# Moving three selection rounds and the sums of the samples' dilated logits on VectorE, in a one-layer hybrid decoder step

**Profile.** How to read it: one execution, slowest core, us unless ns; L and a number is a source line. 1 busy time by engine, 2 the same in 40 slices (tenths; PEclk the granted TensorE clock), 3 DMA queues, 4 the chain that set the end, 5 groups by cost and what they waited for, 6 DMA issues and landing times. The chain is left out here.

```text
span 2105.9 us, 35868 instructions
## 1 busy us (share of the span) xinstructions
PE 1978.7 (94%) x13917; PEld 1812.2 (86%) x13917; DVE 1281.8 (61%) x2450; ACT 708.7 (34%) x1444; POOL 688.4 (33%) x783
## 2 busy tenths in 40 slices
PE   6999899999898997998799989899999999999997
PEld 6878798999897796554499987899999999999997
DVE  5049999999881254543465244787676676643535
ACT  5233222111122464443322145643232232432523
POOL 5786657577891032553300210300010100301000
PEclk9999999999999998999799999899999999999999
DMA  5022132245764733210374112134545532635334
GB/s 175 24 86 78 64 94 81 88 140 171 255 200 154 244 99 90 59 46 1 119 219 137 40 43 70 32 124 139 186 146 165 166 116 87 218 98 175 119 91 138
DMA packets 203405, 251.39 MB, mean 119 GB/s; under 512 B 29028, under 2 KB 183812, under 8 KB 202724
## 3 DMA queue, kind: packets, MB, share of 16 engines
q1 hardware_dynamic: 170516, 167.24, 26.5%
q0 software_dynamic: 9680, 55.22, 7.4%
q10 hardware_dynamic: 23040, 26.63, 3.5%
HBM read 202.36 MB, written 74.00 MB: 131 GB/s over the span
## 5 line engine op out<-in xcount | busy, mean ns | idle before, releaser
L983 PE MATMUL pz<-w_hi,n_hi 128*128 128x384 f32 (+2 forms) x720 | 246.3, 342 | 0.8 <-POOL w_lo L737 0.3
L983 PE MATMUL pz<-w_hi,n_lo 128*128 128x384 f32 (+2 forms) x720 | 240.3, 334 | 0.0
L983 PE MATMUL pz<-w_lo,n_hi 128*128 128x384 f32 (+2 forms) x720 | 240.0, 333 | 0.0
L890 DVE MATCH_REPLACE8 sel<-m,sel 128x1024 f32<-128x1024 f32 (+4 forms) x224 | 205.9, 926 | 0.0
L887 DVE MAX8 m<-sel 128x8 f32<-128x1024 f32 (+4 forms) x224 | 198.0, 929 | 0.2
L3744 PE MATMUL p_c<-n_t_hi,blk 128*128 128x264 f32 x1120 | 192.4, 286 | 1.8 <-DVE blk L3461 1.8
L3744 PEld LDWEIGHTS p_c<-n_t_hi,blk 128*128 128x128 f32 x1120 | 160.1, 190 | 2.0 <-issue 2.0
L983 PEld LDWEIGHTS pz<-w_hi,n_hi 128*128 128x128 f32 x720 | 138.4, 192 | 16.7 <-issue 14.9
L3744 PE MATMUL p_c<-mix_hi,blk 128*128 128x264 f32 x816 | 141.2, 285 | 0.0
L983 PEld LDWEIGHTS pz<-w_hi,n_lo 128*128 128x128 f32 x720 | 138.7, 193 | 0.0
L983 PEld LDWEIGHTS pz<-w_lo,n_hi 128*128 128x128 f32 x720 | 138.6, 192 | 0.0
(11 more groups left out here) (505 smaller groups left out, 5111.2 us busy)
## 6 DMA issues: line engine op xcount, KB each, us to landing
shared<-in_w_in SPq DMA_DIRECT2D x26, 768.0 KB, 4.7
blk_raw<-in_w_ffn_in SPq DMA_DIRECT2D x72, 256.0 KB, 3.0
relu<-z_qb SPq DMA_DIRECT2D x24, 512.0 KB, 5.2
blk_raw<-in_w_ffn_out SPq DMA_DIRECT2D x58, 192.0 KB, 2.4
z_b<-z ACTq DMA_DIRECT2D x48, 192.0 KB, 1.9
gates<-z ACTq DMA_DIRECT2D x48, 176.0 KB, 3.1
gate<-gates SPq DMA_DIRECT2D x24, 352.0 KB, 3.4
out_new_win_sample<-in_cache_win_kv POOLq DMA_DIRECT2D x8, 1016.0 KB, 5.6
```

Source lines behind the costliest of these rows:

```text
L890: dve.match_replace(out=sel[0:r, o:o + n], in_to_replace=m8[0:r, u, :], in_values=sel[0:r, o:o + n], imm_value=PICKED).then_inc(s_rep, 1)
L983: m = pe.matmul(out, tokens(a, k, i), b[:, n % 2, k, 0:w], start=(k == 0 and p == 0), stop=(k == KC - 1 and p == 2))
```

**Starting point.**

| what | us |
|---|---|
| median of three runs | 2096.66 |
| the profiled execution, its own time | 2107.78 |
| its span | 2105.9 |
| TensorE busy in the span | 1978.7 (94%) |
| VectorE busy in the span | 1281.8 (61%) |
| GpSimd busy in the span | 688.4 (33%) |
| TensorE turns the logits (line 1102), start | 636.2 |
| VectorE's softmax (lines 932 to 953), start of first and of last instruction | 637.02 and 647.38 |

**Computes.**

```python
z = rms_norm(h, g) @ w_in_l          # one projection for all heads, and two gates
# mixer A: a score for every query and key, the 256 best keys of each query are attended
dots = jnp.einsum('bqhd,bsd->bqhs', qi, ki)
sc = jnp.einsum('bqh,bqhs->bqs', wi * IDX_SCALE, jax.nn.relu(dots))
_, sel = lax.top_k(sc, topk)         # topk = 256
# mixer B for the samples: 3 dilated windows, keys from a cache and the new tokens
s = jnp.einsum('bqhd,bqkhd->bqhk', q, kv_sel[:, :, :, 0]) * ATTN_SCALE
p = jnp.exp(s - logsumexp(s)); o = jnp.einsum('bqhk,bqkhd->bqhd', p, kv_sel[:, :, :, 1])
```

**Modification.** Three of the 16 rounds of tiles 7 and 6 that stood behind a weighing each are now done after the last weighing. The sums of the dilated logits, which stood behind the last 24 rounds of the last series, now stand behind rounds 23, 25, 27, 29 and 31 of tiles 5 and 4 (the first five) and behind rounds 0 to 18 of the last series (the other 19). The product of the new queries with the head mask follows the sum of unit 12 instead of unit 6.

```diff
+UNSHARED = (15, 18, 21)
+LOGIT_ROUNDS = (23, 25, 27, 29, 31)
...
+                def logit(u):
+
+                    g, b = WIN_UNITS[u]
+                    w = WIN_KEYS[g]
+                    dve.wait_ge(s_quart, u + 1)
+                    dve.tensor_reduce(logit_t[0:w, g, b * 16:b * 16 + 16], q_near[0:w, u % 3, :].rearrange("p (r e) -> p r e", e=HD)[:, :, 0:16],
+                                      AX, ALU.add).then_inc(s_logit, 1)
+                    if u == 12:
+                        dve.wait_ge(s_new, 16 * 11)
+                        for h in range(BH):
+                            q = dve.tensor_scalar(q_exp[:, :, h, :], q_near_row[:, :, :], hmask[:, AKV + h:AKV + h + 1], None, ALU.mult)
+                        q.then_inc(s_qexp, 1)
...
+                rounds = 0
                 for p in range(EARLY, len(PAIRS)):
                     weigh(p)
-                    best((7, 6), p - EARLY)
-                for rnd in range(len(PAIRS) - EARLY, ROUNDS):
+                    if p not in UNSHARED:
+                        best((7, 6), rounds)
+                        rounds += 1
+                for rnd in range(rounds, ROUNDS):
                     best((7, 6), rnd)
                 for rnd in range(ROUNDS):
                     best((5, 4), rnd)
+                    if rnd in LOGIT_ROUNDS:
+                        logit(LOGIT_ROUNDS.index(rnd))
                 dve.wait_ge(s_scs, 3)
                 new = sel[0:NS, SEL_OFF["s"] + PAST:SEL_OFF["s"] + NKS]
                 chain(dve.tensor_tensor(new, new, new_idx[:, :], ALU.add))
-                for rnd in range(ROUNDS - len(WIN_UNITS)):
+                for rnd in range(ROUNDS):
                     best(("s", 3, 2), rnd)
-                for u, (g, b) in enumerate(WIN_UNITS):
-                    best(("s", 3, 2), ROUNDS - len(WIN_UNITS) + u)
...
+                    if rnd + len(LOGIT_ROUNDS) < len(WIN_UNITS):
+                        logit(rnd + len(LOGIT_ROUNDS))
 
                 dve.wait_ge(s_lt, 1)
```

**Forecast.** The prediction took TensorE to bound the stretch: 2096.7 us, less 8 us of relu waits, plus 50 us of standing for a late softmax, gave 2139 us. It predicted 2138 us, 8 in 10 between 2124 and 2150.

**After the run.** Run time went up by 2.0%.

The kernel takes 2141.94 us after the change (median of four runs, 2137.95 to 2143.86), against 2096.89 us before it (four runs): 1.0205 times as long, 95% interval 1.0185 to 1.0224, that is 39 to 47 us more. The profiled execution after took 2143.86 us with a span of 2142.0 us.

The account below looks back on a forecast made before the run.

Parts of the forecast that it names:

- The place where VectorE's work counts: Whole stretch: TensorE sets the time, so a change on VectorE counts only where TensorE waits for VectorE.
- The start of the softmax: Behind the last series on VectorE: softmax starts at about 687 instead of 637 us, after 13 rounds of 4.64 us.
- The softmax itself: On VectorE behind the last rounds: from its start at about 687 us to probabilities ready at about 692 us.
- The wait of TensorE: At the probabilities: TensorE gets there at about 640 us and stands for some 50 us, ScalarE with it.
- The stand before the first sum: VectorE, done with round 23 at about 431 us, stands about 48 us until the first product at 479 us.
- The gain from the weighings: TensorE's 8.4 us of waits for ScalarE's relu behind 222 us mostly go away: about 8 us gained.
- The sum: Total time: 2096.7 us less 8 us gained plus 50 us lost gives 2139 us.
- The few us that were to come back in transfers: During TensorE's stall at the probabilities: transfers landing then may give back a few us.
- The way to the other side: Behind the last sum: if the rounds didn't delay the softmax, only the 8 us stay, 2088 us; no separate chance.

**Why the prediction was right.**

The main cause of the 45 us (2096.89 to 2141.94 us): the change puts 13 selection rounds between the last sum of the logits and the softmax. They take 60.6 us (620.04 to 680.61 us of the trace), and TensorE, which used to find the probabilities ready, stands for 54.0 us before it can turn them. With the same kernel and only the softmax put ahead of the last 11 rounds, the time fell from 2141.94 to 2083.43 us. This is shown, not only argued.

- **The place where VectorE's work counts.** The prediction took TensorE for the engine that sets the time and counted a shift on VectorE only where TensorE waits for it. That held: with the softmax ahead, VectorE's selection ended at about 686 us, 4 us later than with the change, and the time was still the shortest of all.
- **The start of the softmax.** It was forecast at about 687 us: the last product at 625, 13 rounds of 4.64 us, then the tail of the selection. It came at 681.84 us. The rounds were right (60.6 us against 60). The last product ended at 619.8 us, 5 us earlier than forecast. The prediction moved it by the 8 us of the weighings alone and left out that the sums, standing earlier themselves, free the query buffers earlier: with the sums moved alone it ended at 628.6 us instead of 633.6, with the three rounds moved alone at 625.1, as forecast. Before the change GpSimd waited 7.3 us for loads in this stretch, after it not at all.
- **The softmax itself.** The prediction gave it 5 us without saying why, although it had taken 10 us before (637.02 to 647.38). It took 5.3 us (681.84 to 687.10, start of its last instruction), since VectorE waited 1.80 us instead of 6.88 for the exponentials of ScalarE, which had stood idle for 55.0 us. The number was right, the reason wasn't given.
- **The wait of TensorE.** Forecast 50 us, measured 54.0. TensorE got to the probabilities at 633.4 us (687.4 - 54.0) and not at 640, and they were ready 5 us earlier than forecast. Getting there earlier only made the wait longer. In all three kernels with 13 rounds behind the last sum, the probabilities were turned 67.6 us behind the last product.
- **The stand before the first sum.** Forecast 48 us, measured 48.38, with both of its ends 3 to 4 us earlier than forecast. The prediction told it as the beginning of the loss. By itself it costs nothing: with all sums put into the last series the first stand was 16.0 us, the waits of VectorE for products added up to the same 65.9 us (66.3 with the change), and the time was 2138.26 us, as with the change; with the softmax ahead the stand was 47.7 us and the time 2083.43 us.
- **The gain from the weighings.** Forecast 8 us. The waits for the relu went from 8.4 us to none behind 222 us; the granted clock of 1.00 instead of 0.96 over these 43 us is worth another 1.7 us by an estimate (0.04 x 43). TensorE's gate steps began 11.2 us earlier (466.2 instead of 477.4). Of the times it was 9.4 us: 2151.38 us with the sums moved alone, 2141.94 with both. It reaches the end through GpSimd, whose last product came 8.8 us earlier (619.8 instead of 628.6), since TensorE waits for the probabilities in either case.
- **The sum.** 2096.7 - 8 + 50 = 2139 us was forecast and 2141.94 measured. That the two lie so close is in part luck: in the traces the probabilities were turned 38.9 us later than before (648.5 to 687.4), where the forecast of 692 us meant 43.5, and the rest came behind the wait or lies in the scatter of single executions. The few us that were to come back in transfers didn't: TensorE's waits for cached values were 7.2 us after and 7.5 before. The way to the other side gave 2088 us if the rounds didn't delay the softmax. With the softmax put ahead they don't, and the time was 2083.43 us, 0.9919 to 0.9963 of before, though VectorE still stood.

What stays open: with the three rounds moved alone the kernel took 2093.29 us, 0.9981 to 1.0004 of before, so at most a small part of the gain shows. TensorE there stood once for 8.7 us, behind a load that GpSimd waited 13.5 us for, but it had lost 7.2 us in that stretch before the change too, and the traced execution was the fastest of twelve (2085.86 us); what keeps the median up isn't shown. Nor is how the gain splits with the softmax ahead: the sums moved and the softmax ahead, without the moved rounds, wasn't tried.

**What to carry to other kernels.**

On an engine that works through one list in order, look at what stands between the last input of an urgent step and that step: if producers move earlier but bulk work is left in between, the urgent step moves later by the whole of it, less what the producers gained (here 60.6 us of rounds less 15 us, 45 us). A wait that is visible on such an engine (48 us here) is not the cost yet; follow it to the engine that sets the time and see what it waits for last. And a step that frees a buffer belongs to the path of the engine that fills it: with the sums moved earlier, GpSimd's last product came 5 us earlier (628.6 instead of 633.6), the three rounds being left in place.

**What the runs showed of the hardware.**

Behind the long wait TensorE's clock was lower. Busy times and granted clock of the kernel after in 4 us behind the wait, which ended at 687.39 us:

```profile
688.00:692.00 4.00, 4.00 (x16) 3.99 (x15) 0.00 (x0) 1.15 (x11) 0.00 (x0) 0.50 0.13 47
```

TensorE was granted 0.50, the lower of its two levels, 1.2 instead of 2.4 GHz, after 54 us without work; the four transpositions that ended the wait took 421 ns each (median) where they took 272 ns before the change. By an estimate from this row, 4 us at half clock did the work of 2, a term of about 2 us that the prediction didn't hold.

The Trainium skill, "TensorE: Matmul & The Clock Gate", Part 1, says that the clock shows two levels and that an idle TensorE falls back to the lower one. The trace agrees: 0.50 behind the wait, 1.00 in the stretch of weighings in which TensorE no longer waited.
